# Dots of some gathered rows on GpSimd and ScalarE, and a wider matching of experts that are chosen twice

## The edit

Matching begins at row 28 instead of 32, so 36 columns are matched instead of 32, and 32 of them may carry a second dot instead of 24. Nineteen first dots leave VectorE: rows 4, 5, 8, 9 and so on up to 25 (two of four), and rows 28, 32 up to 52 (one of four). GpSimd multiplies such a row elementwise with a copy of the tokens in SBUF, after it has issued the gather of the row 8 further on, and ScalarE adds it up with a copy that accumulates, ahead of the gelu of its group. ScalarE also makes the tokens' copies that VectorE made. The matmuls that spread the gates go bank by bank, seven columns in each, and VectorE takes a bank as it is done. The order of some marking changes, and buffers and semaphores are moved to make room.

```diff
-FIRST_MATCHED = 32
+FIRST_MATCHED = 28
 MATCHED = ROWS - FIRST_MATCHED
-MAINS = 24
+MAINS = 32
 MARK = 80
+ROUTED = 7
 SKIPPED = 4 * NK * NK
 FOUR = 4
-BLOCKS = [(0, 8), (8, 16), (16, 24), (24, 32)]
-EARLY = 2
+APART = 1
+BLOCKS = [(0, 4), (4, 12), (12, 20), (20, 28), (28, 36)]
+EARLY = 3
...
+def multiplied_apart(n):
+
+    return FOUR <= n < ROWS - PART and n % FOUR < (2 if n < FIRST_MATCHED else APART)
+
+
+APARTS = [n for n in range(ROWS) if multiplied_apart(n)]
+INPLACE = [n for n in APARTS if n < FIRST_MATCHED]
+
+
+def apart_before(n):
+
+    return sum(i < n for i in APARTS)
+
+
+def dotted_before(n):
+
+    return n - apart_before(n)
...
         def routed_gates(s):
-            place, at = s // (MAINS // 4), 2 * MATCHED * (s % (MAINS // 4))
-            return bank(2 + place // 2, place % 2)[:, at:at + 2 * MATCHED]
+            at = 2 * MATCHED * (s % ROUTED)
+            return (bank(2, 0), bank(2, 1), bank(3, 0), bank(3, 1), bank(1, 1))[s // ROUTED][:, at:at + 2 * MATCHED]
...
+        def product_of(n):
+
+            return ring[:, n % SLOTS, 0:D] if n < FIRST_MATCHED else apart[:, (apart_before(n) - len(INPLACE)) % 2, :]
...
-            def route_gates():
+            def route_gates(a, b):
                 pe.wait_ge(match_copied, mates_copied(MAINS // FOUR))
-                for s in range(MAINS):
+                for s in range(a, b):
                     last = mm(routed_gates(s), mate_rows[:, s, :].bitcast(f32), gate_halves[:, :, :].rearrange("p h n -> p (h n)"), True, True)
-                last.then_inc(match_summed, 1)
+                    if s % ROUTED == ROUTED - 1 or s == MAINS - 1:
+                        last.then_inc(match_summed, 1)
...
             turn_mates()
-            route_gates()
+            route_gates(0, ROUTED)
             add_rows(*GROUPS[BEFORE - 2])
+            route_gates(ROUTED, MAINS)
...
-                sc.wait_ge(u_dotted, GROUPS[n][1])
+                for i in range(*GROUPS[n]):
+                    if multiplied_apart(i):
+                        sc.wait_ge(multiplied, apart_before(i) + 1)
+                        act(product_of(i), product_of(i), ACT.Copy, accum_out=dots[:, p, i % TOPK:i % TOPK + 1]).then_inc(row_summed, 1)
+                if apart_before(GROUPS[n][1]):
+                    sc.wait_ge(row_summed, apart_before(GROUPS[n][1]))
+                sc.wait_ge(u_dotted, dotted_before(GROUPS[n][1]))
                 act(acts[:, p, part], dots[:, p, part], ACT.Gelu_apprx_tanh, scale=ss2[:, 2:3]).then_inc(gelu_ready, 1)
...
+            act(token_rows[:, :], Q[0][:, :], ACT.Copy).then_inc(rows_kept, 1)
...
+            act(token_parts[:, :], token_rows[:, :], ACT.Copy, scale=ss2[:, 2:3]).then_inc(rows_kept, 1)
...
+            def multiply(n):
+
+                pool.wait_ge(row_loaded[n % SLOTS], landed(n))
+                if n == APARTS[0]:
+                    pool.wait_ge(rows_kept, 2)
+                if apart_before(n) >= len(INPLACE) + 2:
+                    pool.wait_ge(row_summed, apart_before(n) - 1)
+                nc.gpsimd.tensor_tensor(product_of(n), ring[:, n % SLOTS, 0:D], token_rows[:, :], ALU.mult).then_inc(multiplied, 1)
...
+                if n >= PART and multiplied_apart(n - PART):
+                    multiply(n - PART)
...
-                    dve.wait_ge(row_loaded[i % SLOTS], landed(i))
-                    V.tensor_tensor_reduce(out=to, in0=row, in1=Q[0][:, :], scale=1.0, scalar=0.0,
-                                           op0=ALU.mult, op1=ALU.add, accum_out=dots[:, p, j:j + 1]).then_inc(u_dotted, 1)
+                    if not multiplied_apart(i):
+                        dve.wait_ge(row_loaded[i % SLOTS], landed(i))
+                        V.tensor_tensor_reduce(out=to, in0=row, in1=Q[0][:, :], scale=1.0, scalar=0.0,
+                                               op0=ALU.mult, op1=ALU.add, accum_out=dots[:, p, j:j + 1]).then_inc(u_dotted, 1)
+                    elif paired:
+                        dve.wait_ge(row_loaded[i % SLOTS], landed(i))
...
-                chain(V.tensor_scalar(token_parts[:, :], Q[0][:, :], ss2[:, 2:3], None, ALU.mult))
+                dve.wait_ge(rows_kept, 3)
...
             def match_gates(a, b):
-                dve.wait_ge(match_summed, gates_routed())
                 for s in range(a, b):
+                    if s % ROUTED == 0:
+                        dve.wait_ge(match_summed, gates_routed(s + 1))
...
-            dve.wait_ge(x2_done, 1)
+            mark_keys(range(0, 1))
+            dve.wait_ge(rows_kept, 2)
             dot_rows(0)
             for p in range(2):
...
-            mark_keys(range(0, EARLY))
+            mark_keys(range(1, EARLY))
...
-            match_gates(0, FOUR)
+            match_gates(0, ROUTED)
             weigh(BEFORE - 1)
-            match_gates(FOUR, MAINS)
+            match_gates(ROUTED, MAINS)
...
```

More of the change, by code:

```diff
@@ L172, in build_program @@
         y_gained, y_sb = y_rows[:, 0:HALF_D], y_rows[:, HALF_D:]
+        mate_dots = sb(ctx, "mate_dots", [128, MAINS])
         own_ids = sb(ctx, "own_ids", [128, MATCHED], mybir.dt.int32)
@@ L178, in build_program @@
         token_parts = sb(matching, "token_parts", [128, D], f32r)
-        oh1 = sb(matching, "oh1", [128, MATCHED, NK], bf16)
-        oh2 = sb(matching, "oh2", [128, MATCHED, NK], bf16)
+        naming = ExitStack()
+        oh1 = sb(naming, "oh1", [128, MATCHED, NK], bf16)
+        naming.close()
+        products = [y_rows[:, :], sb(matching, "products", [128, D])[:, :]]
+        sb(matching, "oh1_tail", [128, MATCHED * NK // 2 - D])
+        showing = ExitStack()
+        oh2 = sb(showing, "oh2", [128, MATCHED, NK], bf16)
+        showing.close()
+        apart = sb(matching, "apart", [128, 2, D])
+        if MATCHED > 32:
+            sb(matching, "oh2_tail", [128, (MATCHED - 32) * NK // 2])
         iota_bf, ident_bf = sb(matching, "iota_bf", [128, NK], bf16), sb(matching, "ident_bf", [128, 128], bf16)
@@ L197, in build_program @@
         mate_token, mate_column = sb(matching, "mate_token", [128, MAINS], bf16), sb(matching, "mate_column", [128, MAINS])
-        mate_gate, mate_dots = sb(matching, "mate_gate", [128, MAINS]), sb(matching, "mate_dots", [128, MAINS])
+        mate_gate = sb(matching, "mate_gate", [128, MAINS])
         mate_acts, mate_weight = sb(matching, "mate_acts", [128, MAINS]), sb(matching, "mate_weight", [128, MAINS])
@@ L204, in build_program @@
         mate_rows = sb(matching, "mate_rows", [128, MAINS, 128], f32r)
-        products = [y_rows[:, :], sb(matching, "products", [128, D])[:, :]]
         oh1T = sb(matching, "oh1T", [128, MATCHED, 128], bf16)
@@ L266, in build_program @@
         ring = sb(ctx, "ring", [128, SLOTS, 2 * D])
+        token_rows = sb(ctx, "token_rows", [128, D])
         Q = [ctx.enter_context(nc.psum_tensor(f"Q{i}", [128, 1024], f32)) for i in range(4)]
@@ L309, in build_program @@
         y_stored = sem("y_stored")
-        sq_added, final_spread, final_ready = sem("sq_added"), sem("final_spread"), sem("final_ready")
-        constants_set, pads_set, sq_ready, x_ready, total_ready = (
-            sem("constants_set"), sem("pads_set"), sem("sq_ready"), sem("x_ready"), sem("total_ready"))
+        sq_added, final_spread, rows_kept = sem("sq_added"), sem("final_spread"), sem("rows_kept")
+        constants_set, sq_ready, x_ready, total_ready = (
+            sem("constants_set"), sem("sq_ready"), sem("x_ready"), sem("total_ready"))
         cq_done, stats_done, kv_done = sem("cq_done"), sem("stats_done"), sem("kv_done")
-        cq_squared, kv_squared, var_ready, root_ready, inv_ready = (
-            sem("cq_squared"), sem("kv_squared"), sem("var_ready"), sem("root_ready"), sem("inv_ready"))
+        latents_squared, var_ready, root_ready, inv_ready = (
+            sem("latents_squared"), sem("var_ready"), sem("root_ready"), sem("inv_ready"))
         cqn_ready, cq_turned, cqT_ready, q_done, q_copied, q_rotated = (
@@ L345, in build_program @@
             sem("out_squared"), sem("out_paired"), sem("out_root"), sem("out_inv"), sem("y_ready"))
+        multiplied, row_summed = sem("multiplied"), sem("row_summed")
         dve_step = sem("dve_step")
@@ L355, in block_of @@
         def block_of(g):
-            return g // 8
+            return (g + 4) // 8
         def second_marked(b):
@@ L374, in mates_turned, with gates_routed @@
             return 2 * fours + 1 + n
-        def gates_routed():
-            return 2 * fours + 1 + MAINS // FOUR + 1
+        def gates_routed(n):
+            return 2 * fours + 1 + MAINS // FOUR + (n + ROUTED - 1) // ROUTED
         def mates_fetched(n):
-            return gates_routed() + n
+            return gates_routed(MAINS) + n
         def marks_copied(n):
@@ L469, in _ @@
                 mm(bank(3, 1), junk[:, 0:128], junk[:, 0:512], True, True)
-            pe.wait_ge(pads_set, 1)
+            pe.wait_ge(constants_set, 3)
             for k in range(KD):
@@ L843, in _ @@
             add_rows(*GROUPS[0])
```

(28 more changed lines are left out.)

## The program it belongs to

```python
s1, s2 = q[..., 0, :] @ keys1.T, q[..., 1, :] @ keys2.T      # 8 heads, 128 keys a side
v1, i1 = top_k(s1, 16); v2, i2 = top_k(s2, 16)
best, flat = top_k(v1[..., :, None] + v2[..., None, :], 16)  # over 256 sums
expert = i1[flat // 16] * 128 + i2[flat % 16]                # one of 16384
gate = softmax(best)
act = gelu(einsum('thkd,td->thk', u[expert], x))             # the dots, d = 1024
y = einsum('thk,thkd->td', gate * act, v[expert])
```

## Where the time went without the edit

| what | value |
|---|---|
| time, median of 3 (lowest to highest) | 282.72 us (281.04 to 282.85) |
| the profiled execution's own time | 281.14 us |
| its span, slowest of 8 cores | 279.3 us (276.5 to 279.3) |
| busy: TensorE, VectorE, ScalarE, GpSimd | 215.2, 217.9, 86.6, 73.1 us |
| DMA | 88.52 MB, mean 317 GB/s |
| software queue (the gathers) | 63.71 MB in 9520 packets |
| row gather from issue to landing, median | 23.3 us (rows 0 to 31), 20.5 us (later) |
| chain of waits, end of a DMA step on a ring slot | 118.38 us |
| chain of waits, end of the last DMA step | 268.24 us |

### Its profile

How to read it: one execution, slowest core, us unless ns; L and a number is a source line. 1 busy time by engine, 2 the same in 40 slices (tenths; PEclk the granted TensorE clock), 3 DMA queues, 4 the chain that set the end, 5 groups by cost and what they waited for, 6 DMA issues and landing times.

```text
span 279.3 us, 3952 instructions; the slowest of 8 cores (276.5 to 279.3 us)
## 1 busy us (share of the span) xinstructions
PE 215.2 (77%) x1254; PEld 111.0 (40%) x1254; DVE 217.9 (78%) x710; ACT 86.6 (31%) x239; POOL 73.1 (26%) x82
## 2 busy tenths in 40 slices
PE   7899999999994673774387918999477966965793
PEld 3676445556863540222255303963112312211220
DVE  3556674454599989799989999977999999999471
ACT  3337335521222352139683013210012012012124
POOL 1110000000167405273002526116314424425000
PEclk9999999999999599596558968659859779779779
DMA  5999999999989999999999999999999999999940
GB/s 137 302 327 305 349 322 332 337 347 345 332 291 299 344 340 334 347 341 348 336 343 347 338 340 309 334 339 321 348 347 334 351 340 337 352 340 325 302 173 38
DMA packets 16535, 88.52 MB, mean 317 GB/s; under 512 B 2621, under 2 KB 3901, under 8 KB 7413
## 3 DMA queue, kind: packets, MB, share of 16 engines
q0 software_dynamic: 9520, 63.71, 67.0%
q1 hardware_dynamic: 6996, 24.57, 26.7%
HBM read 91.41 MB, written 0.26 MB: 328 GB/s over the span
## 4 chain that ended last, share of the span: by engine, by line
PE 31%; DVE 25%; DMA 21%; issue 11%; ACT 7%; POOL 2%; SPq 2%; DVEq 0%; POOLq 0%; ACTq 0%
PE Q L464 28%; DMA ring<-experts,expert 10%; DMA ring<-experts,fetched 8%; DVE products L1432 4%; DVE ring L1426 3%; DMA x<-x_cols 3%; DVE y_rows L1510 3%; POOL ring L1114 2%; ACT marks L887 2%; DVE y_rows L1426 2%; DVE oh L1488 1%; DVE topi L1342 1%; ACT w_diag L887 1%; ACT L887 1%; SPq L411 1%
## 5 line engine op out<-in xcount | busy, mean ns | idle before, releaser
L464 PE MATMUL Q<-ring,w_diag 128*64 128x512 f32 x256 | 76.7, 733 | 30.5 <-ACT w_diag L887 24.1
L1114 POOL DMA_INDIRECT ring<-experts,expert x32 | 33.7, 1053 | 108.6 <-DVE expert L1367 57.5
L464 PEld LDWEIGHTS Q<-ring,w_diag 128*64 128x64 f32 x256 | 19.3, 162 | 72.6 <-issue 36.9
L1114 POOL DMA_INDIRECT ring<-experts,fetched x30 | 31.3, 1042 | 54.1 <-PE Q L464 47.3
L1426 DVE CUSTOM_DVE_ANT_0 ring<-ring,Q 128x1024 f32<-128x1024 f32 x32 | 37.3, 1217 | 2.0 <-DMA ring<-experts,expert 2.0
L1426 DVE CUSTOM_DVE_ANT_0 y_rows<-ring,Q 128x1024 f32<-128x1024 f32 x28 | 34.1, 1217 | 1.8 <-DMA ring<-experts,fetched 1.6
L887 ACT ACTIVATE acts<-dots,ss 128x4 f32<-128x4 f32 (+2 forms) x18 | 5.3, 297 | 87.4 <-DVE dots L1426 87.4
L1432 DVE CUSTOM_DVE_ANT_0 products<-ring,Q 128x1024 f32<-128x1024 f32 x24 | 29.2, 1217 | 2.2 <-PE Q L464 2.1
L464 PE MATMUL Q<-token_parts,mate_rows 128*128 128x512 f32 x48 | 20.4, 520 | 3.6 <-DVE mate_dots L1432 3.6
L887 ACT ACTIVATE w_diag<-small_t,weight 128x64 f32<-128x64 f32 x62 | 16.6, 337 | 17.7 <-DVE weight L1443 12.7
L464 PEld LDWEIGHTS Q<-token_parts,mate_rows 128*128 128x128 f32 x48 | 8.8, 225 | 24.8 <-issue 14.8
(11 more groups left out here) (266 smaller groups left out, 310.7 us busy)
## 6 DMA issues: line engine op xcount, KB each, us to landing
wq<-w_query SPq DMA_DIRECT2D x8, 1024.0 KB, 21.1
w_conv<-w_conv SPq DMA_DIRECT2D x12, 512.0 KB, 14.2
x<-x_cols SPq DMA_DIRECT2D x8, 264.0 KB, 7.3
w_out_conv<-w_out SPq DMA_DIRECT2D x2, 1024.0 KB, 21.8
w_out_att<-w_out SPq DMA_DIRECT2D x2, 1024.0 KB, 24.6
w_first_t<-w_first SPq DMA_DIRECT2D x8, 208.0 KB, 7.5
w_uq_t<-w_uq SPq DMA_DIRECT2D x1, 768.0 KB, 10.8
ring<-experts,expert POOLq DMA_INDIRECT x32, 23.3
```

Of the source, the lines that this page charges most:

```text
L464: return nc.tensor.matmul(out, lhsT, rhs, start=start, stop=stop)
L1114: nc.gpsimd.indirect_dma_start(ring[:, n % SLOTS, :], None, experts_d, bass.IndirectOffsetOnAxis(ap=index, axis=0), bounds_check=NK * NK - ...
```

## Expected

The prediction took the kernel to be bound by the bytes fetched where the change acts: 2.9 us saved by fewer bytes, 0.5 us added for thinner transfers, so -2.4 us to 280.3 us, range 277.0 to 284.0.

## On the chip

The edit cost 13.2% of the run time.

The changed kernel takes 319.47 us (median of 4 runs, 317.87 to 320.49) against 282.04 us before: a ratio of 1.132, 95% interval 1.126 to 1.139. It is 37 us slower, where 2.4 us less was forecast. In some executions, whatever the kernel, the cores of one die show a lower TensorE clock and end later; ratios and intervals leave such executions out, and the longer of the two times of experiment 3 is one of them.

What follows compares the result with a forecast made beforehand.

Steps and rivals of the forecast that it cites:

- No DMA idles for VectorE, so the bytes set the end: Where the change acts, DMA engines are nine tenths busy or more; 1.0 MB less to fetch saves 2.9 us.
- Paired rows go by at 2.62 us, under the 2.87 us from gather to gather: In the paired rows, VectorE's 2.62 us each (23 steps in 60.2 us) is under the gather spacing, so off the path.
- VectorE loses 13 us, and the margin only widens: On VectorE, 19 first dots go and 8 second ones come: 11 x 1.22 = 13 us less, off the path.
- Two sums on ScalarE ahead of its gelu: Before the matching ends, these and four more columns of cells (1.1 us) move gather 32's 161.5 us to about 163.
- Gather 28 at about 163 us, and the queue stays filled until then: At the matching's end, gather 28 is released about 163 us; row 27 lands about 167, so DMA has work until then.
- The way to the other side: GpSimd's in-order waits between gathers and late gather 28 dry the queue some 6 us: 286 us; slower by over 1%: 0.17.

Runs made afterwards that it cites:

- experiment 3: The changed kernel with all first dots on VectorE, while GpSimd still makes 19 products in halves that nobody reads: 313.53 us in the profiled run, 321.41 in another.

## Review

### Why the prediction was wrong

The prediction was 280.3 us, 2.4 us less than before; the kernel takes 319.5 us, 37 us more. The main cause is that 19 dots were given to GpSimd and ScalarE: GpSimd's products hold up VectorE's work on SBUF beside them, and the gelus wait for the sums. With those dots back on VectorE and all else as in the change, the kernel took 297.97 us: 21.5 us of the loss. The second cause is 8 more second dots on VectorE: with 24 of them instead of 32 it took 287.20 us, 10.8 us less. The third is the matching's start at row 28, with four more columns, 4.0 us (287.20 - 283.25, the time with neither the offload nor the wider matching). What was left of the change then took 283.25 us, the time of the kernel before. The runs were timed on different chips; by each one's ratio to the kernel before on its own chip (1.132, 1.057, 1.014, 1.001) the three parts are about 21, 12 and 3.5 us, with some 3 us of uncertainty on the first two.

- **"No DMA idles for VectorE, so the bytes set the end": this step failed, and it is why VectorE's work was put off the path.** The bytes fell as estimated, by 1.03 MB on core 1 (63.84 to 62.81), and nothing was gained. From the end of the matching to the end of the kernel VectorE's work bounds as well: with 8 more second dots and all dots on VectorE, that stretch took 125.6 to 127.1 us instead of 113.4 to 118.8. On a core of that run the DMA engines were busy for 0.98 to 1.00 of every window from 160 to 260 us, and still the core ended 8.6 us later than before (287.3 against 278.7 us); the transfers were merely done earlier, ahead of the end by more. A DMA share near 1 says that the queue is filled, not that the end waits for it.
- **"Paired rows go by at 2.62 us, under the 2.87 us from gather to gather": a comparison that proved nothing.** The gathers were spaced by ring slots that came free behind TensorE's adds, which follow VectorE's dots: in the page before, 47.3 us of GpSimd's idle time ahead of them are put down to those adds. So 2.87 us was not the price of a transfer alone. A count of VectorE's work would have told more: it was busy for 99.6 of 113.9 us in that stretch on core 1.
- **"VectorE loses 13 us, and the margin only widens": the step that cost most.** The sum put nothing against the offload but the waits counted below, and it cost 21.5 us. A product on GpSimd takes 2.36 us and stretches much of what VectorE does beside it with all operands in SBUF: a mark of 1.22 us took 3.38 us, an operation on 8 elements 2.12 us. The dots, with an operand in PSUM, kept 1.22 us. With products that nobody used, the same 247 instructions of VectorE from its first dot to the end of the matching took 72.6 us instead of 63.1, and the kernel took 313.5 us against 298.0 (one run). This is what the Trainium skill, "SBUF — State Buffer", section "Who interferes with whom", states: VectorE's second SBUF port pair is GpSimd's only one, an operation with two SBUF inputs contends with a GpSimd operation that reads SBUF, and one with at most one SBUF input outside the two-port modes doesn't. The trace agrees, for the dots (1.21 us beside a product, one input in SBUF) as for the marks (3.38 us, two inputs in SBUF). The operation on 8 elements (2.12 us) and a cast (3.02 us, 0.22 us before the change) have one input in SBUF and were held too, which by that section takes a two-port mode; which mode they ran in no run shows.
- **"Two sums on ScalarE ahead of its gelu": named, but mis-sized.** Together with the four more columns they were to move the end of the matching by some 1.5 us. VectorE idled 10.8 us behind such gelus before the matching ended, 0.5 us without the offload: once 2.8 us for a product on GpSimd, and once 6.2 us because ScalarE, whose sums take 1.04 us each, still had copies of the matching to make. VectorE came to these waits earlier by the dots it was spared (8 x 1.22 = 9.8 us), and nothing was left of them.
- **"Gather 28 at about 163 us, and the queue stays filled until then": it was 182.9 us on the slowest core and 171.7 to 172.2 us on the four cores of the other die.** The end of the matching came 16.8 us later on core 1 than before: 9.8 us from the stretched and waiting time just described and 7.0 us from a first dot that started later, most of it stretched as well. Row 27 was to land at about 167 us (118.4 + 16 x 3.1 is 168.0), but it was not even asked for until 171.3 us, because the ring slots came free 16.4 us later. The DMA engines were busy for only 0.31 of the time from 160 to 180 us.
- **The way to the other side named what happened, but not what cost.** It was a queue that runs dry for some 6 us around 165 us by GpSimd's order of work, and it was priced at 286 us. On core 1 the queue was dry from 160 to 170 us, and again around 182 us. But from its first dot to the end VectorE has no wait for a gather among those listed for this core; it waits for ScalarE and TensorE. What the products do to VectorE and the second dots were left out.

The groups of VectorE on core 1 of the changed kernel, from the end of the matching to the end of the kernel, show the stretching also where the weights of the paired rows are made (x count, busy us, mean ns, idle):

```profile
L1503 DVE TENSOR_TENSOR weight<-acts,gate_kept 128x4 f32<-128x4 f32 (+1 forms) x9 | 7.2, 796 | 0.1
...
L1595 DVE COPY gate_halves<-gate_all 64x36 f32<-64x36 f32 x2 | 3.3, 1646 | 0.0
...
L1590 DVE SCALAR_TENSOR_TENSOR is_main<-other,is_main 128x32 f32<-128x32 f32 x1 | 2.7, 2699 | 0.0
...
L1606 DVE SCALAR_TENSOR_TENSOR gate_kept<-skip,gate_all 128x36 f32<-128x36 f32 x1 | 2.3, 2339 | 0.0
```

and the same operations with all first dots on VectorE, core 7:

```profile
L1503 DVE TENSOR_TENSOR weight<-acts,gate_kept 128x4 f32<-128x4 f32 (+1 forms) x9 | 1.4, 157 | 0.0
...
L1595 DVE COPY gate_halves<-gate_all 64x36 f32<-64x36 f32 x2 | 0.4, 176 | 0.0
L1590 DVE SCALAR_TENSOR_TENSOR is_main<-other,is_main 128x32 f32<-128x32 f32 x1 | 0.2, 191 | 0.0
...
L1606 DVE SCALAR_TENSOR_TENSOR gate_kept<-skip,gate_all 128x36 f32<-128x36 f32 x1 | 0.2, 190 | 0.0
```

These four groups alone took 15.5 us instead of 2.2, 13.3 us more, as much as the 11 first dots that VectorE was spared in that stretch (11 x 1.22 = 13.4 us). The trade was even there, and the waits came on top: the stretch took 136.7 us against 127.0. VectorE was busy for 114.6 us of it against 112.5, and idle for 22.1 us against 14.5, in the change mostly behind ScalarE and TensorE.

What stays open: how much of the 21.5 us is stretching and how much is waiting for products and sums. Products that nobody used, made in halves and from other operands, cost 15.6 us in one run; but they came on top of dots that VectorE still made, so the two don't simply add up to the change. Nor does any run separate VectorE's part of the eight second dots from TensorE's; that VectorE sets the end there rests on its being idle for 13.6 of 126.2 us, where TensorE is idle for 34.2 us (all dots on VectorE, core 3).

### What to carry to other kernels

Before work is moved from VectorE to GpSimd, sort what VectorE will do meanwhile by where its operands lie: here a 2.36 us product put 1 to 2 us on most operations it met whose operands all lay in SBUF, even one on 8 elements, and nothing on dots with an operand in PSUM, so saving 1.22 us a dot did not pay. Look too at what the engine that is to take the sums still has to do when they are wanted: here ScalarE's own copies held them up. Where two engines look full, don't read the bound from the busier share; ask of each what its work adds up to from the last release to the end, and put one cost more on it (8 more dots of 1.22 us moved the end by 10.8 us, with the DMA engines at 0.98 to 1.00). When a wait is moved ahead by n transfers, count which transfers are still out when it ends, on the core that is latest there and not on the one in the page.

### What the hardware did that was not expected

- A small VectorE operation that starts during a GpSimd product isn't slowed in proportion but held until the product is over: 8 elements took 2.12 us beside a 2.35 us product that began 0.27 us earlier. Some aren't held at all: a search for eight indices with its operands in SBUF took 0.28 us inside a product. Products in halves of about 1.07 us held them for about 1 us each, and the total over a stretch stayed alike (9.5 us against about 9).
- On some cores all engines crawl between 83 and 96 us, ahead of the first dots: ScalarE waits up to 17.2 us for something outside the core's own work ("remote" in its timeline), and TensorE makes one or two matmuls and then idles 1.1 us, again and again. TensorE's timeline on core 1 of the changed kernel:

```profile
83.34 0.98 PE L500 MATMUL Q<-wq,hT 128*64 128x128 f32 x10
85.42 0.38 PE L500 MATMUL Q<-wq,hT 128*64 128x128 f32 x2 [1.10 <-issue]
86.91 0.38 PE L500 MATMUL Q<-wq,hT 128*64 128x128 f32 x2 [1.10 <-issue]
```

  It is in the kernel before as well, on cores 0 to 3, whose first dots start at 97.2 to 99.7 us instead of 92.2 to 93.6; there the end doesn't show it, as their spans were 276.5 to 279.1 us and the others' 277.4 to 279.3. With the matching from row 28, 24 second dots and no offload the late cores end last (285.0 against 277.1 us in one run), and in the changed kernel they do too (314.2 to 318.6 against 310.9 to 311.3 us). Its cause was not tried.
